# The V sum of the last two token tiles as a dense product over the whole expert table

### What is the reference?

```python
def one_block(xb):
    ...
    g = softmax(best_s)                       # 8 heads x 16 picks a token
    u = jnp.take(u_tab, expert, axis=0)       # u_tab, v_tab: (16384, 1024)
    a = gelu(einsum('td,thkd->thk', xb, u)) * g
    v = jnp.take(v_tab, expert, axis=0)
    return einsum('thk,thkd->td', a, v)
...
y = rms_norm(h + peer, lnf_w)
```

### What was edited?

V rows are gathered for tiles 0 to 2 only (384 indirect DMAs where there were 640). The order of the gathers becomes: 48 of U, then U and V in turn up to U pick 304, then one V for two of U until the 384 are done, then U alone. For tiles 3 and 4 the picks' weights are spread into a dense matrix `wide[t]` of 16384 experts by 128 tokens: for each token a 128x128 product of two one-hot matrices, `second_hot` (made on GpSimd) and `first_hot` times the weight (made on VectorE), four tokens to a PSUM bank, which ScalarE copies out with a strided read. Tile 3's matrix is built beside the last dots of tile 4, from unit 262 on; tile 4's behind the last dot. Then V is read once, as 128 blocks of 128 consecutive rows (512 KB each, direct DMA into the ring of 14 slots), and each block is multiplied with both tiles' matrices, two matmuls of 128 columns by 512 a tile. Tile 4 runs 6 blocks behind tile 3. The matrices lie over the weights and work buffers of the tile steps, and h of tile 3 is kept in DRAM meanwhile.

```diff
+GATHERED = 3
+SUMMED = (3, 4)
+BATCH = 4
+BATCHES = P // BATCH
+LEAD = 6
...
-ALL_UNITS = UNITS * TILES + V_AFTER
+ALL_UNITS = UNITS * TILES
...
+def v_before(n):
+    lag, steady = GROUP + LAG, 2 * PICKS
+    if n <= lag:
+        return 0
+    if n <= lag + steady:
+        return n - lag
+    return min(GATHERED * PICKS, steady + (n - lag - steady) // 2)
...
+BUILD_FROM, BUILD_UNITS, SUM_AT = 262, 56, 300
...
 # GpSimd
+            def second_keys(t, b):
...
+                for i in range(BATCH):
+                    at = slice(BATCH * b + i, BATCH * b + i + 1)
+                    last = nc.gpsimd.tensor_scalar(second_hot[number % 2][:, i, :], gap[:, :], low[t][:, at], None, ALU.is_equal)
+                last.then_inc(second_ok, 1)
+            def load_block(i):
+                if i < SLOTS:
+                    pool.wait_ge(dot_ok, TILES * PICKS - SLOTS + i + 1)
+                else:
+                    pool.wait_ge(held_used, HELD + i - SLOTS + 1)
+                pool.dma_start(row_slot[block_slot(i)], a["v"][KEYS * i:KEYS * i + KEYS, :]
+                               ).then_inc(row_in[block_slot(i)], 16)
-            for n in range(TILES * PICKS + GROUP + LAG):
-                if n < TILES * PICKS:
-                    gather_u(n)
-                if n >= GROUP + LAG:
-                    gather_v(n - GROUP - LAG)
+            for n in range(TILES * PICKS):
+                gather_u(n)
+                for m in range(v_before(n), v_before(n + 1)):
+                    gather_v(m)
+                for b in batches_behind(n):
+                    second_keys(3, b)
+            for b in left_batches():
+                second_keys(3, b)
+            for b in range(2):
+                second_keys(4, b)
+            for i in range(SLOTS):
+                load_block(i)
+            for b in range(2, BATCHES):
+                second_keys(4, b)
+            for i in range(SLOTS, KEYS):
+                load_block(i)
 # TensorE
+            def widen(t, b):
+                number = BATCHES * (t - GATHERED) + b
+                pe.wait_ge(first_ok, number + 1)
+                pe.wait_ge(second_ok, number + 1)
+                if number >= 2:
+                    pe.wait_ge(ev_wide, number - 1)
+                for i in range(BATCH):
+                    last = mm(F[number % 2][:, KEYS * i:KEYS * i + KEYS], second_hot[number % 2][:, i, :],
+                              first_hot[number % 2][:, i, :], start=True, stop=True)
+                last.then_inc(mm_wide, 1)
+            def add_block(t, i):
...
+                for c in range(2):
+                    last = mm(sum_of[t][:, 512 * c:512 * c + 512], wide[t][:, i, :],
+                              row_slot[block_slot(i)][:, 512 * c:512 * c + 512],
+                              start=False, stop=(i == KEYS - 1), skip_group_check=True)
...
+            residual_sum(4)
+            turn_gated(4)
+            for b in range(BATCHES):
+                widen(4, b)
+                if b % 5 == 4:
+                    add_block(3, b // 5)
+            for i in range(LEAD, KEYS + LEAD):
+                if i < KEYS:
+                    add_block(3, i)
+                add_block(4, i - LEAD)
 # ScalarE
+            def copy_wide(t, b):
...
+                copy(wide[t][:, :, BATCH * b:BATCH * b + BATCH], F[number % 2][:, :].rearrange("p (t i) -> p i t", t=BATCH)
+                     ).then_inc(ev_wide, 1)
 # VectorE
+            def first_keys(t, b):
...
+                for i in range(BATCH):
+                    at = slice(BATCH * b + i, BATCH * b + i + 1)
+                    last = v.tensor_scalar(first_hot[number % 2][:, i, :], gap[:, :], high[t][:, at], weight_t[t][:, at],
+                                           ALU.is_equal, ALU.mult)
+                last.then_inc(first_ok, 1)
```

More of the change, by code:

```diff
@@ L187, in group_at, with weighed_at @@
     return g - 1 if at == 0 and 1 <= g <= NGROUPS else None
-def finish_at(number):
-    t, at = divmod(number - V_AFTER + 1, UNITS)
-    return t - 1 if at == 0 and 1 <= t <= TILES else None
+def weighed_at(number):
+    if number == LAST_WEIGHED:
+        return V_GROUPS - 1
+    g = group_at(number, 1)
+    return None if g == V_GROUPS - 1 else g
+def v_before(n):
[5 more added lines that the diff above has]
+    return min(GATHERED * PICKS, steady + (n - lag - steady) // 2)
 def u_place(n):
-    return n if n < GROUP + LAG else 2 * n - GROUP - LAG
+    return n + v_before(n)
+V_PLACE = {v: n + 1 + v for n in range(TILES * PICKS) for v in range(v_before(n), v_before(n + 1))}
 def v_place(n):
-    return 2 * n + GROUP + LAG + 1 if n < TILES * PICKS - GROUP - LAG else n + TILES * PICKS
+    return V_PLACE[n]
+PLACES = TILES * PICKS + GATHERED * PICKS
 def row_count(place):
@@ L211, in rows_at, with finish_at, batches_at, batches_behind @@
 def rows_at(number):
-    return range(DOTS * (number - V_AFTER), DOTS * (number - V_AFTER) + DOTS) if number >= V_AFTER else ()
+    return range(v_before(DOTS * number), v_before(DOTS * number + DOTS))
+def finish_at(number):
+    rows = rows_at(number)
+    return rows[-1] // PICKS if rows and rows[-1] % PICKS == PICKS - 1 else None
+BUILD_FROM, BUILD_UNITS, SUM_AT = 262, 56, 300
+def batches_at(number):
+    at = number - BUILD_FROM
+    if not 0 <= at < BUILD_UNITS:
+        return ()
+    return range(BATCHES * at // BUILD_UNITS, BATCHES * (at + 1) // BUILD_UNITS)
+def batches_behind(n):
+    return batches_at((n - 8) // DOTS) if n % DOTS == 0 else ()
+def left_batches():
+    return range(batches_at((TILES * PICKS - 2 - 8) // DOTS)[-1] + 1 if batches_at((TILES * PICKS - 2 - 8) // DOTS)
+                 else max(b for n in range(TILES * PICKS) for b in batches_behind(n)) + 1, BATCHES)
+def block_slot(i):
+    return (PLACES + i) % SLOTS
+def idx_total(t):
+    return SHARE * PARTS * (t + 1) if t < GATHERED else SHARE * PARTS * GATHERED + t - GATHERED + 1
 def chunks(t):
@@ L263, in tables @@
                pick_row=np.repeat(np.eye(HD)[:, 0:2], P, axis=1),
-               count16=np.tile(np.arange(TOPK)[None, :], (P, 1)))
+               count16=np.tile(np.arange(TOPK)[None, :], (P, 1)),
+               key_numbers=np.tile(np.arange(KEYS)[None, :], (P, 1)))
     return {k: np.ascontiguousarray(v.astype(np.float32)) for k, v in out.items()}
@@ L285, in build, with carve @@
         WB = 3
-        wblk = sb("wblk", [P, WB, D_MODEL])
         PJ, MIX, R = 0, 3072, 4096
[L288 to L292, removed]
+        WORK = R + 6016
+        late = sb("late", [P, WORK + WB * D_MODEL + 2 * HEADS * QD + HEADS // 2 * RANK + 2 * HEADS * HD])
+        early = sb("early", [P, KD * D_MODEL + Q_KEPT * D_MODEL + HP * KEYS])
+        def carve(whole, lo, k, n):
+            return whole[:, lo:lo + k * n].rearrange("p (k n) -> p k n", k=k)
+        work = late[:, 0:WORK]
+        wblk = carve(late, WORK, WB, D_MODEL)
+        w_uq = carve(late, WORK + WB * D_MODEL, 2, HEADS * QD)
+        w_ukt = carve(late, WORK + WB * D_MODEL + 2 * HEADS * QD, HEADS // 2, RANK)
+        w_uv = carve(late, WORK + WB * D_MODEL + 2 * HEADS * QD + HEADS // 2 * RANK, 2, HEADS * HD)
+        w_o_all = carve(early, 0, KD, D_MODEL)
+        w_q_kept = carve(early, KD * D_MODEL, Q_KEPT, D_MODEL)
+        subk = carve(early, KD * D_MODEL + Q_KEPT * D_MODEL, HP, KEYS)
+        wide = {3: carve(early, 0, KEYS, P), 4: carve(late, 0, KEYS, P)}
+        SPARE = KEYS * P
         gap = sb("gap", [P, P])
@@ L360, in build @@
         slot_user = {u_place(n): ("u", n) for n in range(TILES * PICKS)}
-        slot_user.update({v_place(n): ("v", n) for n in range(TILES * PICKS)})
+        slot_user.update({v_place(n): ("v", n) for n in range(GATHERED * PICKS)})
         pj = wv(PJ, IN_COLS)
@@ L424, in build @@
         eidx_f = [wv(R + 5504 + 256 * i, 256) for i in range(PARTS)]
+        pick_f = wv(R + 5504, PICKS)
+        flat_cos, flat_sin = (ap[:, :, :].rearrange("p t c -> p (t c)")[:, 0:P] for ap in (cos64, sin64))
+        turned = {3: pair_idx[:, 1, :], 4: flat_cos.bitcast(U32)}
+        high = {3: kvw[:, 0:P], 4: flat_sin}
+        low = {3: kvw[:, P:2 * P], 4: late[:, SPARE:SPARE + P]}
+        weight_t = {3: late[:, SPARE + P:SPARE + 2 * P], 4: late[:, SPARE + 2 * P:SPARE + 3 * P]}
+        halves = [wv(PJ + P * i, P).bitcast(U32) for i in range(2)]
+        h_kept = keys_all[:, 0:D_MODEL]
+        first_hot = [three(ap, BATCH) for ap in (held64[:, :], keys_all[:, 1024:1536])]
+        second_hot = [three(keys_all[:, 1536 + 512 * i:2048 + 512 * i], BATCH) for i in range(2)]
+        y_last = {3: h_kept, 4: hbuf[:, :]}
         F = [ctx.enter_context(nc.psum_tensor(f"F{i}", [P, 512], F32)) for i in range(4)]
@@ L473, in build @@
         outs_done = sem("outs_done")
-        new_ckv_out = sem("new_ckv_out")
+        kept_out = sem("kept_out")
         y_out = sem("y_out")
@@ L667, in _ @@
                 sp.wait_ge(st_stored[i], 16 * len(range(i, HEADS, ST_BUFS)))
+            sp.wait_ge(ev_ps, 4 * TILES)
```

(144 more changed lines are left out.)

73 lines of the change are left out of this document (50 added, 23 removed).

### Where does the old version spend its time?

How to read it: one execution, slowest core, us unless ns; L and a number is a source line. 1 busy time by engine, 2 the same in 40 slices (tenths; PEclk the granted TensorE clock), 3 DMA queues, 4 the chain that set the end, 5 groups by cost and what they waited for, 6 DMA issues and landing times.

```text
span 1959.1 us, 18953 instructions
## 1 busy us (share of the span) xinstructions
PE 1551.5 (79%) x6535; PEld 620.6 (32%) x6535; DVE 1240.8 (63%) x3197; ACT 271.9 (14%) x650; POOL 1230.6 (63%) x1302
## 2 busy tenths in 40 slices
PE   7997869977789868896878767778997766666677
PEld 4573435632243622242343512124454000000010
DVE  1489876599765776367744788975458954544420
ACT  2321212101131011011211001021111000000000
POOL 0125575666777665567776676774676777677773
PEclk9999889987899989898988977887898676666679
DMA  8869999999999999999999999999899999999998
GB/s 308 290 237 396 364 409 409 386 409 391 410 409 410 409 405 410 410 377 410 409 387 409 409 409 409 402 398 392 338 409 409 409 409 409 410 410 409 409 409 320
DMA packets 219744, 765.32 MB, mean 391 GB/s; under 512 B 26592, under 2 KB 34336, under 8 KB 218624
## 3 DMA queue, kind: packets, MB, share of 16 engines
q0 software_dynamic: 186608, 686.24, 88.4%
q1 hardware_dynamic: 30640, 74.94, 10.2%
q10 hardware_dynamic: 2400, 2.92, 0.4%
HBM read 756.81 MB, written 7.19 MB: 390 GB/s over the span
## 4 chain that ended last, share of the span: by engine, by line
PE 30%; DMA 29%; DVE 21%; POOL 13%; issue 6%; ACT 2%; SPq 0%; DVEq 0%; POOLq 0%; ACTq 0%
DMA rows<-in_v,pair_idx 22%; PE acc L1088 9%; DVE rows L1822 8%; POOL rows L718 7%; POOL rows L708 6%; DMA rows<-in_u,eidx 5%; PE F L765 4%; PE F L1017 3%; PE F L979 3%; PE F L940 2%; DVE work L1701 1%; DVE work L1709 1%; PE F L895 1%; DVE work L1703 1%; DVE work L1761 1%
## 5 line engine op out<-in xcount | busy, mean ns | idle before, releaser
L1088 PE MATMUL acc<-rows,spread_w 128*32 128x512 f32 x2560 | 778.3, 742 | 305.1 <-DMA rows<-in_v,pair_idx 304.3
L1822 DVE CUSTOM_DVE_ANT_0 rows<-rows,xps 128x1024 f32<-128x1024 f32 x640 | 763.2, 1218 | 398.2 <-DMA rows<-in_u,eidx 396.0
L708 POOL DMA_INDIRECT rows<-in_u,eidx x640 | 606.7, 948 | 330.3 <-issue 159.3
L718 POOL DMA_INDIRECT rows<-in_v,pair_idx x640 | 612.6, 957 | 295.5 <-issue 155.5
L1088 PEld LDWEIGHTS acc<-rows,spread_w 128*32 128x32 f32 x2560 | 112.6, 119 | 860.7 <-DMA rows<-in_v,pair_idx 705.5
L1017 PE MATMUL F<-work,wblk 128*128 128x128 f32 x640 | 81.7, 284 | 13.5 <-DMA wblk<-in_w_q 11.4
L1017 PEld LDWEIGHTS F<-work,wblk 128*128 128x128 f32 x640 | 76.2, 197 | 30.1 <-issue 16.5
L765 PE MATMUL F<-wblk,work 128*128 128x512 f32 (+1 forms) x192 | 81.8, 574 | 2.7 <-ACT work L1216 2.7
L979 PE MATMUL F<-w_o_all,work 128*128 128x512 f32 x160 | 76.2, 625 | 4.5 <-ACT work L1325 2.5
L765 PE MATMUL F<-wblk,keys_all 128*128 128x512 f32 (+1 forms) x96 | 48.4, 589 | 15.7 <-ACT work L1216 14.2
L1017 PEld LDWEIGHTS F<-work,w_q_kept 128*128 128x128 f32 x480 | 56.9, 198 | 10.9 <-issue 10.1
(11 more groups left out here) (276 smaller groups left out, 1435.6 us busy)
## 6 DMA issues: line engine op xcount, KB each, us to landing
wblk<-in_w_in SPq DMA_DIRECT2D x40, 512.0 KB, 6.8
wblk<-in_w_q SPq DMA_DIRECT2D x40, 512.0 KB, 7.8
rows<-in_u,eidx POOLq DMA_INDIRECT x640, 11.2
rows<-in_v,pair_idx POOLq DMA_INDIRECT x640, 11.4
rows<-in_w_in POOLq DMA_DIRECT2D x4, 2048.0 KB, 12.7
rows<-in_w_q POOLq DMA_DIRECT2D x10, 512.0 KB, 13.6
w_o_all<-in_w_o SPq DMA_DIRECT2D x8, 512.0 KB, 7.6
w_q_kept<-in_w_q SPq DMA_DIRECT2D x6, 512.0 KB, 12.7
```

The costliest lines, as they stand in the source:

```text
L708: nc.gpsimd.indirect_dma_start(row_slot[u_place(n) % SLOTS], None, a["u"], bass.IndirectOffsetOnAxis(eidx[:, t % 2, pick:pick + 1], 0)).th ...
L718: nc.gpsimd.indirect_dma_start(row_slot[v_place(n) % SLOTS], None, a["v"], bass.IndirectOffsetOnAxis(pair_idx[:, t % 2, item:item + 1], 0) ...
L1088: last = mm(acc[lo:lo + ROPE, 512 * c:512 * c + 512], spread_w[:, g % 2, at:at + ROPE], row_slot[v_place(q) % SLOTS][:, 512 * c:512 * c + ...
L1822: v.tensor_tensor_reduce(row_slot[at % SLOTS], row_slot[at % SLOTS], xps[:, :], 1.0, 0.0, ALU.mult, ALU.add, dots[:, g % 2, k:k + 1]).then ...
```

### What were the times without the change?

| | before |
|---|---|
| median of the runs | 1956.37 us |
| the profiled execution's own time (its span) | 1959.1 us |
| DMA moved | 765.32 MB, mean 391 GB/s |
| PE busy | 1551.5 us |
| DVE busy | 1240.8 us |
| POOL busy | 1230.6 us |
| ACT busy | 271.9 us |

### Faster or slower?

Run time went up by 15.0%.

The changed kernel takes 2252.98 us (median of four runs, 2250.91 to 2257.11), against 1955.82 us for the kernel before on the same chips: 1.150 times as long, with a 95% interval of 1.145 to 1.154. I had predicted 1950 us within 1892 to 2008 us, so it is a clear miss.

A forecast was written before the change was run, and what follows sets the result against it. The rate of the gathers was to set the pace: last dot from 1888 us, 266 earlier less 35 and 35, at about 1693. Then 1693 + 38 + 215 + 10 = 1956, said as 1950 us, 8 times in 10 between 1892 and 2008.

The forecast's parts named there:

- The dense product behind the last dot: Serial on TensorE after tile 4's matrix: 250 tile blocks, each two matmuls of 0.43 us, take 215 us.
- The step that hung on it: In the dense product, TensorE's matmul time exceeds the 1.28 us in which a block lands for each two pairs.
- GpSimd's one-hot operations: Ahead of the last dot, 128 operations for tile 3 between gathers already filling GpSimd: 0.27 us each, 35 us.
- the strongest way to a loss: GpSimd's one-hot operations cost 0.6 us, delaying both builds; end about 2010 us; slower by over 0.5% given 0.38.
- The building of tile 4's matrix: Serial behind the last dot: 32 batches at about 1.2 us each, 38 us.
- the six blocks multiplied in between: During the building of tile 4's matrix: 6 of the blocks hidden in its 38 us.
- The tile steps: From 1028 to 1566 us, 105 gathers (134 us) go; the stretch shrinks about 86, perhaps 100 us: loss 35 us.

### Why was the prediction wrong?

**The main cause: each float32 matmul was priced at half of what it takes.** The dense product behind the last dot makes 512 calls of a 128-column by 512 matmul. The prediction took a record of eight such instructions in 3.44 us as eight matmuls, 0.43 us each, and came to 215 us. But each call in float32 is two instructions in the trace: the eight were four calls, and a call takes 0.86 us. The stretch took 428 us, during which TensorE was busy all the time at its full granted clock. With half of the matmul calls left out the kernel took 2042.6 us where the whole took 2253; with the loading of 114 of the 128 blocks left out it took 2264.4 us, no less. The missing factor of two is 213 of the 303 us between 1950 and 2253. It was to be seen ahead: the gathered sum makes 2 calls a pick, 1280 for 640 picks, and the profile before counts 2560 instructions on that line:

```profile
L1088 PE MATMUL acc<-rows,spread_w 128*32 128x512 f32 x2560 | 778.3, 742 | 305.1 <-DMA rows<-in_v,pair_idx 304.3
```

**The step that hung on it.** I held the stretch to be somewhat above the stream, 1.7 us a block against 1.28 us of arrival. In fact 3.44 us a block (128 rows of V multiplied for both tiles) exceed even the 2.56 us that two gathers take, one for each tile. The change trades DMA time, 328 us for 256 gathers of 1.28 us, for 440 us of TensorE time (128 blocks of 3.44), nearly all of it serial behind the last dot. In bfloat16, where a call is one instruction and both tiles' four calls take 0.88 us, the same stretch goes at the stream's 1.25 us a block, and the kernel took 1979.8 us with nothing else changed.

**GpSimd's one-hot operations: right as a mechanism, mis-sized.** I priced an operation at 0.27 us without a row for it; it takes 0.605 us. I had named 0.6 us as the strongest way to a loss, and that price came true, but with an end of only 2010 us, since the dense product behind it was priced at half. The delay of the last dot by what is built beside the dots is 66 us (1733 against 1667 in the run without any V sum for the last two tiles), where I had 35 for GpSimd's operations and nothing for the other engines' part. The building of tile 4's matrix took 86 us for my 38, which had been put at 1.2 us a batch without asking what GpSimd needs: four operations of 0.6 us are 2.4 us. With one operation on a single column for every four on 128 the last dot came 46 us earlier, the matrix took 54 us, and the kernel 76 us less. The other 20 us of the 66 stay open. Of the 54 us TensorE was busy 49.6, so the six blocks multiplied in between (six of 1.72 us) were not hidden in the build, as I had assumed: they lengthen it.

**The tile steps: right, and a little under-priced.** Fewer gathers could not shorten the steps of tiles 3 and 4 in full, since VectorE and its other waits fill them. I let them end 86 to 100 us earlier instead of 134 and counted with the hopeful end, a loss of 35 us. With the V sums of the last two tiles left out they ended 88 us earlier, VectorE waited for U rows only 1 us in tile 4's steps, and the last dot came 222 us earlier instead of 266, a loss of 44 us.

**The strided read out of PSUM: of no account.** The prediction gave it no price. With a plain copy the kernel took 2249.34 us for 2252.98.

**What the change could have been.** With the product in bfloat16 and GpSimd's operations moved to VectorE it took 1916.13 us, and with ScalarE making them, tile 4's ahead of time, and two blocks to a slot, 1867.29 us, 4.6% below the kernel before. The idea of reading the table once for two tiles was sound as far as the DMA queues go; it was the float32 product that undid it. Both versions round V and the weights of the last two tiles to bfloat16, which a user has to accept. A float32 version that beats the kernel before was not found: even with the one-hot operations on VectorE it took 2195.8 us.

### What carries over to other kernels?

Before an operation is priced from a group of the trace, divide the group's count by the number of calls that the code makes: a float32 matmul was two instructions here, and the time of one was half of the truth. When work moves from a full queue to an engine, price the new work per unit against what it replaces (3.44 us a block against 2.56 us for two gathers) and ask whether it lies beside the old bottleneck or behind it. A small operation without a row of its own gets a range, not the hopeful end of it, above all on an engine that already has no slack.

### What did the runs show of the hardware?

- A float32 matmul of 128 columns by 512 took 0.86 us in two instructions at a granted clock of 1.00; in bfloat16 both tiles' four calls took 0.88 us together, a quarter of 3.44. In the 428 us of unbroken float32 matmuls the granted clock did not fall.
- GpSimd's comparison of 128x128 took 605 ns, of 128x1 362 ns on average; VectorE's comparison with a multiplication, 128x128, 343 ns. The Trainium skill, GPSIMD Engine Reference, section 4.1 (Engine selection), calls GpSimd roughly at line rate for elementwise operations with one input. If that means VectorE's pace, this trace does not agree at 128 elements a partition (605 ns against 343), where more than half of the time did not depend on the size.
- ScalarE read PSUM with a stride of 128 elements and wrote pieces of four in 586 ns for 128x512; a plain copy took 585.
- A direct DMA of GpSimd that turns float32 into bfloat16 on the way read one block of 512 KB every 1.25 us. The indirect gathers of float32 in the kernel before took 1.28 us for as many bytes read, so that half as many bytes were written gained next to nothing.
- ScalarE's activation with a bias of its own for each partition took 389 ns for 128x128 in the trace, four of them in a row 1.26 us, 0.31 each, since they overlap.
